# Twelve query and key tiles of the third mixer computed as three couples of pairs by seven quarter products

## The edit

Tiles 16 to 19, 22 to 25 and 28 to 31 form three couples of two pairs of tiles. Each pair is computed as a 2x2 by 2x2 block product (tokens split by parity, features by halves, tile by tile) in seven quarter products of four 128x128 by 128x128 matmuls instead of eight. The token sums `V_S`, made before for the values, are now made at tile 5 and shared. VectorE makes four weight sums of 128x512 for each pair (`mixed_queries`) and three additions to the results; ScalarE reads the banks five times for each pair and makes the turned copies from `PR` once the sums are complete. The tiles between the couples are computed as before.

```diff
@@ -93,13 +93,17 @@
 QUARTER = 4 * P
 LO_HI = (slice(0, QUARTER), slice(QUARTER, 2 * QUARTER))
 FINAL = (0, 2, 1, 3, 4, 6, 5, 7)
-OUT_PART, V_PART = 7 * 3, 7 * 7
-OUT_READ, V_READ = 5 * 3, 5 * 3 + 7 * 4
-V_ADDED, V_WEIGHTS, V_TOKENS = 3 * 3, 4 * 7, 4 * 2
+OUT_PART, B_PART = 7 * 3, 7 * 7
+OUT_READ, B_READ = 5 * 3, 5 * 3 + 7 * 4
+B_ADDED, B_WEIGHTS, V_TOKENS = 3 * 3, 4 * 7, 4 * 2
+COUPLES = (BQ + 8, BK + 2, BK + 8)
+V_PART, V_READ = B_PART + 14 * len(COUPLES), B_READ + 10 * len(COUPLES)
+V_ADDED, V_WEIGHTS = B_ADDED + 6 * len(COUPLES), B_WEIGHTS + 8 * len(COUPLES)
 G_PART, G_READ, G_ADDED = V_PART + 7 * 3, V_READ + 5 * 3, V_ADDED + 3 * 3
 G_WEIGHTS, G_TOKENS = V_WEIGHTS + 4 * 3, V_TOKENS + 4
 GATES_LATE = (((8, 9), (10, 11)), ((12, 13), (14, 15)), ((16, 17), (18, 19)), ((20, 21), (22, 23)))
 MIX_ORDER = (6, 7, 4, 5, 0, 1, 2, 3)
+FIRST_IN2 = (4 + 14 + 4 * 8 + 6 + 2 * (KT + 2) + IN1) // 2
 N_HEAD_BLOCKS = DEPTH * (ADA + IN1 + KT) - 4 * ADA_BLOCKS + IN2 + 8 + ADA + 12 + KT
 FIRST_OUT = (4 + len(FIRST1) + sum(n if what == "gate" else 4 * n for what, _, _, n in SEQUENCE if what == "ada") + GATES) // 2
 FIRST_GATE = (4 + 14 + 4 * 8 + 6 + 2 * (KT + 2) + IN1 + IN2 + EARLY + 1) // 2
@@ -324,6 +328,11 @@
         G_S = [MORE[:, 512 * q:512 * (q + 1)] for q in range(4)] + [X1[:, 1024:1536], X1[:, 1536:2048]]
         G_S = [G_S[0:3], G_S[3:6]]
         G_T = NB.rearrange("p (q k n) -> p q k n", q=4, k=4)
+        Y_ALL = Y.rearrange("p t n -> p (t n)")
+        B_T = [[Y_ALL[:, 512 * (3 * x + q):512 * (3 * x + q + 1)] for q in range(3)] for x in range(2)]
+        B_T = [B_T, [[MORE[:, 512 * q:512 * (q + 1)] for q in range(3)],
+                     [MORE[:, 1536:2048], *(Y_ALL[:, a:a + 512] for a in (3072, 3584))]]]
+        B_Z = SQ[:, 0, 0:SEQ].rearrange("p (x n) -> p x n", x=2)
         G_Z = SQ[:, 0, 0:SEQ].rearrange("p (x n) -> p x n", x=2)
         V_Z = SQ[:, 1, :].rearrange("p (b n) -> p b n", b=2)
 
@@ -447,6 +456,27 @@
         def v_banks(g):
 
             return sc[:, g % 2, 0:SEQ], sc[:, g % 2, 512:512 + SEQ], aux[g % 2][:, 0:SEQ]
+
+        def b_banks(c, x):
+
+            a, b = 512 * (c % 2), 512 * ((c + 1) % 2)
+            return sc[:, x, a:a + P], aux[x][:, 0:P], sc[:, x, b:b + P]
+
+        def b_at(c, x, product):
+
+            return B_PART + 14 * c + {1: 1, 2: 3, 6: 5, 5: 7, 7: 9, 3: 11, 4: 13}[product] + x
+
+        def b_read(c, x, product):
+
+            return B_READ + 10 * c + {1: 1, 6: 3, 5: 5, 7: 7, 4: 9}[product] + x
+
+        def b_added(c, x, product):
+
+            return B_ADDED + 6 * c + {2: 1, 5: 3, 3: 5}[product] + x
+
+        def b_tiles(c, x):
+
+            return [[PR[:, AT[COUPLES[c] + 2 * x + f], tt * P:(tt + 1) * P] for tt in range(TT)] for f in range(2)]
 
         def g_banks(c, x):
 
@@ -1030,7 +1060,8 @@
                 t1, t2, t4 = V_T[g]
                 alpha, beta, gamma = v_banks(g)
                 if g < 2:
-                    pe.wait_ge(scores_taken, IDX_TURN + TT)
+                    pe.wait_ge(quarter_read, V_READ)
+                    pe.wait_ge(quarter_added, V_ADDED)
                     pe.wait_ge(aux_taken, at["aux"])
                 else:
                     pe.wait_ge(quarter_read, V_READ + 5 * (g - 1))
@@ -1051,10 +1082,51 @@
                 sixteenth(alpha, HB[:, 1, 4:8, :], t4, start=False).then_inc(quarter_made, 1)
                 at["owed"] += 2
 
+            def paired_queries(c):
+
+                lo, hi = LO_HI
+                s1, s3, s2, s4 = (V_S[:, q, :, :] for q in range(4))
+                w = {}
+                for x in range(2):
+                    assert at["block"] // UNIT == FIRST_IN2 + COUPLES[c] // 2 + x
+                    w[x] = unit_of_pair()
+                    if c == 0 and x == 0:
+                        pe.wait_ge(scores_taken, IDX_TURN + TT)
+                        pe.wait_ge(aux_taken, at["aux"])
+                    if c:
+                        pe.wait_ge(quarter_added, b_added(c - 1, x, 3))
+                    quarter(b_banks(c, x)[0], w[x][:, 0, lo], HB[:, 0, 0:4, :]).then_inc(quarter_made, 1)
+                for x in range(2):
+                    quarter(b_banks(c, x)[1], w[x][:, 0, hi], HB[:, 0, 4:8, :]).then_inc(quarter_made, 1)
+                for x in range(2):
+                    pe.wait_ge(quarter_read, b_read(c, x, 1))
+                    pe.wait_ge(tokens_mixed, V_TOKENS + 4)
+                    pe.wait_ge(weights_mixed, B_WEIGHTS + 8 * c + 4 * x + 3)
+                    quarter(b_banks(c, x)[0], B_T[c % 2][x][1], s2, start=False).then_inc(quarter_made, 1)
+                for x in range(2):
+                    if c:
+                        pe.wait_ge(quarter_read, b_read(c - 1, x, 4))
+                    quarter(b_banks(c, x)[2], B_T[c % 2][x][0], s1).then_inc(quarter_made, 1)
+                for x in range(2):
+                    pe.wait_ge(quarter_read, b_read(c, x, 6))
+                    quarter(b_banks(c, x)[0], w[x][:, 1, lo], s3, start=False).then_inc(quarter_made, 1)
+                for x in range(2):
+                    pe.wait_ge(quarter_read, b_read(c, x, 5))
+                    quarter(b_banks(c, x)[2], w[x][:, 1, hi], s4, start=False).then_inc(quarter_made, 1)
+                for x in range(2):
+                    pe.wait_ge(quarter_read, b_read(c, x, 7))
+                    pe.wait_ge(weights_mixed, B_WEIGHTS + 8 * c + 4 * x + 4)
+                    quarter(b_banks(c, x)[0], B_T[c % 2][x][2], HB[:, 1, 4:8, :], start=False).then_inc(quarter_made, 1)
+                at["owed"] += 2
+
             for t in range(IN2):
                 if BV <= t < BV + 12:
                     if (t - BV) % 4 == 0:
                         paired_values((t - BV) // 4)
+                    continue
+                if t in COUPLES:
+                    paired_queries(COUPLES.index(t))
+                if any(a <= t < a + 4 for a in COUPLES):
                     continue
                 bank = lin_bank(("in2", t))
                 product(bank[:, 0:SEQ], lambda k: H[:, 0, k, :],
@@ -1697,6 +1769,33 @@
                         fn(BVT[:, 1, f1], alpha, ACT.Copy).then_inc(quarter_read, 1)
                         act.wait_ge(quarter_made, V_PART + 7 * g + 7)
                         fn(BVT[:, 1, f0], alpha, ACT.Copy).then_inc(quarter_read, 1)
+                elif t in COUPLES:
+                    c = COUPLES.index(t)
+                    for x in range(2):
+                        act.wait_ge(quarter_made, b_at(c, x, 1))
+                        fn(b_tiles(c, x)[0][0], b_banks(c, x)[0], ACT.Copy).then_inc(quarter_read, 1)
+                    for x in range(2):
+                        act.wait_ge(quarter_made, b_at(c, x, 6))
+                        fn(b_tiles(c, x)[1][0], b_banks(c, x)[0], ACT.Copy).then_inc(quarter_read, 1)
+                    for x in range(2):
+                        act.wait_ge(quarter_made, b_at(c, x, 5))
+                        if c:
+                            act.wait_ge(quarter_added, b_added(c - 1, x, 5))
+                        fn(B_Z[:, x, :], b_banks(c, x)[2], ACT.Copy).then_inc(quarter_read, 1)
+                    for x in range(2):
+                        act.wait_ge(quarter_made, b_at(c, x, 7))
+                        fn(b_tiles(c, x)[1][1], b_banks(c, x)[0], ACT.Copy).then_inc(quarter_read, 1)
+                    for x in range(2):
+                        act.wait_ge(quarter_made, b_at(c, x, 4))
+                        fn(b_tiles(c, x)[0][1], b_banks(c, x)[0], ACT.Copy).then_inc(quarter_read, 1)
+                    for x in range(2):
+                        act.wait_ge(quarter_added, b_added(c, x, 3))
+                        half_turned(PR[:, AT[t + 2 * x + 1], :]).then_inc(half_in, 1)
+                    for x in range(2):
+                        act.wait_ge(quarter_read, b_read(c, x, 4))
+                        half_turned(PR[:, AT[t + 2 * x], :]).then_inc(half_in, 1)
+                elif any(a < t < a + 4 for a in COUPLES):
+                    continue
                 else:
                     bank, to = take()[:, 0:SEQ], PR[:, AT[t], :]
                     if BQ <= t < BK + 12:
@@ -1972,10 +2071,12 @@
 
             ropes = [0]
 
-            def rope(key, x, cos, sin, halves=False):
+            def rope(key, x, cos, sin, halves=False, turned=None):
                 b = ropes[0] % 2
                 ropes[0] += 1
-                if key is None:
+                if turned is not None:
+                    dve.wait_ge(half_in, turned)
+                elif key is None:
                     dve.wait_ge(half_in, ropes[0])
                 else:
                     dve.wait_ge(lin_taken, turn[key] + 1)
@@ -2248,15 +2349,54 @@
             dve.wait_ge(normed["fin1"], KT)
 
 
+            def mixed_queries(c, x):
+
+                u, (lo, hi), (t1, t2, t4) = FIRST_IN2 + COUPLES[c] // 2 + x, LO_HI, B_T[c % 2][x]
+                w, n = ring[:, u % SLOTS, :, :], B_WEIGHTS + 8 * c + 4 * x
```

(39 more changed lines are left out.)

## The program it belongs to

```python
n = rmsnorm(h, g_mix[l])                                  # 256 tokens x 1024
aq, ak, av, iq, ik, iw, bq, bk, bv, mq = split_cols_2(n @ w_in[l], IN_SPLITS)   # w_in: 1024 x 6212
...
bq = rope(bq.reshape(b, s, B_N_GROUPS * B_HEADS, HEAD_DIM))      # 12 tiles of 128 columns
bk = rope(bk.reshape(b, s, B_N_GROUPS * B_HEADS, HEAD_DIM))      # 12 tiles of 128 columns
y_b = dilated_attention(bq, bk, bv)

def rope(x):
    ...
    return jnp.concatenate([x1 * cos - x2 * sin, x2 * cos + x1 * sin], axis=-1)
```

## Baseline

| | before |
|---|---|
| median of 3 runs | 1033.65 us (1033.62 to 1034.15) |
| profiled execution | 1033.84 us, span 1032.0 us |
| TensorE (PE) busy | 1007.3 us, 98% |
| VectorE (DVE) busy | 473.5 us, 46% |
| ScalarE (ACT) busy | 348.2 us, 34% |
| chain of waits that ended last | PE 90%, DVE 5%, DMA 3% |
| granted TensorE clock, whole span | 9 tenths or more in each of 40 slices |
| 480 to 500 us: PE, DVE, ACT busy | 20.00, 17.90, 9.66 us |
| 540 to 568 us: PE, DVE, ACT busy | 28.00, 11.53, 10.56 us |

### Profiler output for the unedited kernel

How to read it: one execution, slowest core, us unless ns; L and a number is a source line. 1 busy time by engine, 2 the same in 40 slices (tenths; PEclk the granted TensorE clock), 3 DMA queues, 4 the chain that set the end, 5 groups by cost and what they waited for, 6 DMA issues and landing times.

```text
span 1032.0 us, 14552 instructions
## 1 busy us (share of the span) xinstructions
PE 1007.3 (98%) x5388; PEld 708.8 (69%) x5388; DVE 473.5 (46%) x1310; ACT 348.2 (34%) x843; POOL 65.3 (6%) x124
## 2 busy tenths in 40 slices
PE   6999999999999999999999999999999999999996
PEld 2468554547887777888888877799998844444442
DVE  5559836456356665355844524953522510000004
ACT  5224134335053247245553124742121411111112
POOL 0060000032200000000000000000000020000000
PEclk9999999999999999999999999999999999999999
DMA  9972125762234332444344342048657799999996
GB/s 362 420 304 86 42 81 198 290 247 82 83 137 149 123 108 77 153 176 157 136 157 164 123 183 103 2 167 328 244 200 306 270 388 422 419 420 421 421 420 250
DMA packets 33938, 227.51 MB, mean 220 GB/s; under 512 B 4577, under 2 KB 4849, under 8 KB 8112
## 3 DMA queue, kind: packets, MB, share of 16 engines
q1 hardware_dynamic: 30784, 214.97, 53.1%
q10 hardware_dynamic: 1920, 9.80, 2.6%
q0 software_dynamic: 1168, 1.85, 0.5%
HBM read 222.15 MB, written 8.41 MB: 223 GB/s over the span
## 4 chain that ended last, share of the span: by engine, by line
PE 90%; DVE 5%; DMA 3%; issue 1%; ACT 1%; DVEq 0%; SPq 0%; POOL 0%; POOLq 0%; ACTq 0%
PE lin L614 16%; PE lin L1267 9%; PE sc L733 6%; PE sc L630 6%; PE aux L614 5%; PE aux L1267 5%; PE aux L1154 4%; PE sc L838 4%; PE lin L802 3%; PE aux L868 3%; PE sc L1232 3%; PE lin L854 3%; PE sc L614 3%; PE lin L630 3%; PE sc L1021 3%; DVE UN L2106 2%
## 5 line engine op out<-in xcount | busy, mean ns | idle before, releaser
L614 PE MATMUL lin<-H,ring 128*128 128x256 f32 (+1 forms) x752 | 166.7, 384 | 0.0
L614 PEld LDWEIGHTS lin<-H,ring 128*128 128x128 f32 x752 | 142.7, 190 | 23.1 <-issue 4.2
L733 PE MATMUL sc<-H,ring 128*128 128x512 f32 (+1 forms) x192 | 67.3, 496 | 0.0
L2106 DVE SCALAR_TENSOR_TENSOR UN<-UN,cols 128x512 f32<-128x512 f32 (+1 forms) x120 | 66.7, 629 | 0.0
L1480 ACT ACTIVATE SP<-lin 128x512 f32<-128x512 f32 (+2 forms) x88 | 42.1, 486 | 72.1 <-PE lin L854 71.9
L2018 DVE CUSTOM_DVE_ANT_0 SP<-sc,CW,SK 128x512 f32<-128x512 f32 (+1 forms) x48 | 31.8, 662 | 55.4 <-PE sc L838 55.4
L1491 ACT ACTIVATE SP<-SP,ST 128x513 f32<-128x513 f32 (+4 forms) x88 | 53.9, 612 | 6.5 <-DVE ST L2021 6.2
L733 PEld LDWEIGHTS sc<-H,ring 128*128 128x128 f32 x192 | 34.8, 189 | 30.3 <-issue 25.6
L2581 DVE TENSOR_TENSOR PR<-lin,PR 128x512 f32<-128x512 f32 x8 | 5.5, 692 | 93.5 <-PE lin L1267 93.5
L838 PE MATMUL sc<-PR 64*128 64x256 f32 (+3 forms) x240 | 42.2, 434 | 2.9 <-DVE ST L2018 2.1
L1154 PE MATMUL aux<-Y,ring 128*128 128x256 f32 x192 | 41.8, 379 | 0.0
(11 more groups left out here) (460 smaller groups left out, 1710.8 us busy)
## 6 DMA issues: line engine op xcount, KB each, us to landing
ring<-w_stream SPq DMA_DIRECT2D x119, 1024.0 KB, 6.0
SP<-w_stream SPq DMA_DIRECT2D x14, 1024.0 KB, 20.5
UN<-w_stream SPq DMA_DIRECT2D x10, 1024.0 KB, 18.6
PR<-w_stream SPq DMA_DIRECT2D x8, 1024.0 KB, 17.4
CW<-w_stream SPq DMA_DIRECT2D x8, 1024.0 KB, 16.5
X<-w_stream SPq DMA_DIRECT2D x8, 1024.0 KB, 19.1
Y<-w_stream SPq DMA_DIRECT2D x8, 1024.0 KB, 18.7
PR<-ada_in SPq DMA_DIRECT2D x5, 1024.0 KB, 26.4
```

What stands on the lines that cost most here:

```text
L614: m = mm(dst, w[:, k, :], rhs(k), start=n == 0, stop=n == KT - 1)
L733: m = mm(bank[:, 0:ns * SEQ], filling["w"][:, k, :], H[:, 0:ns, k, :], start=k == 0, stop=k == KT - 1)
L2106: ins = v.scalar_tensor_tensor(out=CV[:, t, 0:ns, :], in0=u, scalar=w, in1=CV[:, t, 0:ns, :], op0=ALU.mult, op1=ALU.add)
```

## Expected

TensorE was taken to bound this stage; waits of 6.2 us against 4.0 us gained start the values about 2.3 us later, everything behind just shifting. Forecast 1035.8 us, range 1033.0 to 1038.0.

## Timing with the edit

The kernel now needs 0.6% more time.

The kernel after takes 1039.99 us (median of 4 runs, 1039.26 to 1040.71) against 1033.75 us of before in the same comparison: ratio 1.006, 95% interval 1.0044 to 1.0076, 6.2 us slower. The span of the profiled execution went from 1032.0 to 1038.4 us.

The account below looks back on a forecast made before the run.

Parts of the forecast that it names:

- Gain of TensorE: In the three couples: the change removes 1.35 us of TensorE time from each, 4.0 us in all.
- First couple waits for VectorE's sums: First couple, second pair: its third sum is ready at 505.2, TensorE wants it at 504.0, so 1.2 us lost.
- ScalarE's row ahead of the second couple: Turned copies alternating with rotations: tiles 20 and 21 leave their banks near 527, TensorE stands about 3.5 us.
- Third couple: TensorE stands there about 1.5 us in the same way as in the second couple, with VectorE caught up.
- No loss behind the third couple: Behind the couples: values start about 2.3 us later and all behind just shifts; no wait counted after the third couple.
- a wait costs only its own length: At TensorE's waits in the couples: losses counted as the waits alone, 6.2 us in all, with nothing for a slower clock.
- The token sums at tile 5 fit into VectorE's pauses: At tile 5: the token sums fit into VectorE's pauses, so they add no time.
- The other way out that the forecast named: In the couples: turned copies and rotations follow closer, only the first couple's wait remains, 1031 us; faster by over 0.2%: 0.13.

## Afterwards

### Why the prediction was wrong: the direction was right, the size too small

The forecast was 1035.8 us (2.1 us slower), in a range up to 1038.0; measured were 1039.99 us. In what follows a couple is four tiles, computed as two pairs in seven quarter products each; two ordinary tiles lie between couples, four (32 to 35) behind the third, then the values start.

The main cause of the outcome is that ScalarE comes late to the banks that TensorE needs next. Behind each couple it first makes four turned copies in one row (6.85 us), then two ordinary tiles. VectorE's weight sums add two pauses of ScalarE ahead of the second couple (1.2 and 1.1 us) and one ahead of the third (1.1 us). TensorE waits 3.3 us in the second couple, 2.3 us in the third and 1.0 us at tile 34 for ScalarE, and 1.0 us in the first couple for weight sums. It loses another 1.7 us to half the clock behind the longest wait. The couples' own gain is 3.7 us. With three quarters of the turned copies left out the kernel took 1033.26 us, with the weight sums cut to 2 columns 1033.53 us, with both 1030.31 us (before: 1033.97 us on that chip). So it took both the row of copies and the sums to make the kernel slower, and with both cut no wait is left.

Point by point:

- Gain of TensorE: forecast 4.0 us, from 12.5 us a couple, the pace of the couples of gate tiles that the kernel has already; measured 3.7 us, from 12.60 us a couple. Products with tokens taken by parity (every second token) are a little slower, and an ordinary tile takes 3.458 us, not 3.465.
- First couple waits for VectorE's sums, which come behind its share of the choice of the best keys: forecast 1.2 us, with the sum ready at 505.2; measured 1.0 us, TensorE went on at 505.20. Right.
- ScalarE's row ahead of the second couple: forecast that tiles 20 and 21 leave their banks near 527 and TensorE waits 3.5 us; measured 526.85 and 3.3 us. The mechanism is right, but that the number is so close is in part luck: the additions ahead of the row ended at 515.2 and not near 516, and the row behind them took 0.7 us longer than forecast, for the reason of the next point.
- Third couple: forecast 1.5 us, measured 2.3 us. Four turned copies were priced at 1.53 us each, as from a PSUM bank; from `PR`, which lies in SBUF, they take 1.71 us each, 0.7 us more in four.
- No loss behind the third couple: wrong. The turned copies end at 567.01, tile 32's bank is emptied only then, and tile 34 waits: 1.0 us. At 1.53 us each they would have ended some 0.7 us sooner (an estimate from these rows), so most of this is the same mis-sized term.
- **The step that failed most** is that a wait costs only its own length. The forecast had a wait of 3.5 us in it and ran everything behind it at full pace, a term put at nothing without a reason. The granted clock fell to 0.50 and 32 records took 5.30 instead of 3.57 us. With most of the wait filled by repeated products, and the next product starting as late as before, they took 3.68 us and the kernel 1037.84 us.
- The token sums at tile 5 fit into VectorE's pauses: right. They ran from 466.37 to 469.1, the next rotation began at 469.03.

The differences sum up: 1.7 (clock), 1.0 (tile 34), 0.8 (third couple), 0.3 (gain), 0.2 (there before the change acts), less 0.4 (first two waits), are 3.6 us; measured at the values were 5.87 against the forecast's 2.3. The other way out that the forecast named, turned copies and rotations so close together that only the first couple's wait is left (1031 us), did not come: from the first couple's last addition to the emptied bank of tile 21 it took 11.7 us, against the 11 us forecast.

### What to carry to other kernels

When a change gives the bottleneck engine less to do, write down for each other engine not only how much it gets, but when: here ScalarE had room for the work, but it got 6.85 us of it in one row just ahead of the reads that TensorE needed. Price a wait of TensorE with what follows it: look at the granted clock behind gaps like those of 2.2 and 3.3 us here, and take the duration of a copy from rows with the same source memory.

### What the runs showed of the hardware

- Half the clock after a short stand. After TensorE stood 3.3 us the granted clock was 0.50 for about 3.4 us (528.4 to 531.8), while TensorE was already busy again. With the second set of weight sums moved behind the four rotations the wait was 2.2 us, and in the profiled run the clock was low as well (5.30 us for 32 records), but half of its ten timed runs were 2.0 us shorter, as if it was not. After a wait of 2.2 us in the third couple of the kernel after (546.62 to 550.60, less 1.82) it stayed at 1.00, as it did after waits of 1.4 and 1.1 us with the copies or the sums cut. What decides at this length is open: no run here separates it.
- A filled wait was cheaper than an empty one: with 24 more matmul records in the wait of the second couple and 16 in that of the third the kernel took 1037.84 instead of 1039.99 us. The 32 records behind the longest wait took 3.68 instead of 5.30 us.
- ScalarE copied 32x256 floats from SBUF in 415 ns (median of 48 in the kernel after, 412 to 418), from a PSUM bank in 376 ns (median of 40, 373 to 378), 39 ns apart. "Perfetto Trace Analysis" of the Trainium skill, section "Optimizing Scalar/DVE Operations", gives ScalarE about 93 ns of access overhead on SBUF and 51 on PSUM; their difference of 42 ns agrees with these rows.
